# A fence ahead of the dense parts, parted in two, with the last retention tile's steps between the first output projections

**Profile.** How to read it: one execution, slowest core, us unless ns; L and a number is a source line. 1 busy time by engine, 2 the same in 40 slices (tenths; PEclk the granted TensorE clock), 3 DMA queues, 4 the chain that set the end, 5 groups by cost and what they waited for, 6 DMA issues and landing times.

```text
span 2177.9 us, 39097 instructions; the slowest of 8 cores (2162.2 to 2177.9 us)
## 1 busy us (share of the span) xinstructions
PE 1782.8 (82%) x10788; PEld 826.3 (38%) x10788; DVE 1314.1 (60%) x2711; ACT 1438.5 (66%) x2330; POOL 221.9 (10%) x243
## 2 busy tenths in 40 slices
PE   6899688788886787888888878898787878868895
PEld 3454344444433243434333333333333323325442
DVE  2233366656665436686868356675835564666797
ACT  1222243257667686887977878898797888955562
POOL 1000000000000010121210001110000121100231
PEclk9999888789988898999999899999998899999997
DMA  9798664223215254455535203222420222144320
GB/s 170 142 177 199 120 125 89 51 53 68 47 31 137 100 112 115 115 141 143 150 111 170 71 2 119 78 78 68 163 80 1 97 78 78 68 166 163 142 101 40
DMA packets 59677, 226.60 MB, mean 104 GB/s; under 512 B 6912, under 2 KB 24912, under 8 KB 42576
## 3 DMA queue, kind: packets, MB, share of 16 engines
q0 software_dynamic: 20576, 100.00, 23.1%
q1 hardware_dynamic: 34544, 122.01, 15.8%
q10 hardware_dynamic: 4352, 2.10, 0.4%
HBM read 240.57 MB, written 51.25 MB: 134 GB/s over the span
## 4 chain that ended last, share of the span: by engine, by line
PE 42%; DVE 20%; ACT 16%; issue 14%; DMA 5%; DVEq 1%; ACTq 1%; POOL 0%; POOLq 0%; SPq 0%
PE PS L576 8%; PE PS L942 5%; ACT ARENA L1293 4%; PE PS L900 4%; PE PS L1085 3%; PE PS L934 3%; PE PS L904 3%; ACT ARENA L1289 3%; PE PS L587 2%; PE PS L883 2%; PE PS L919 2%; DVE ARENA L1957 2%; DVE ARENA L1952 2%; DVE ARENA L1972 2%; ACT ARENA L1489 1%
## 5 line engine op out<-in xcount | busy, mean ns | idle before, releaser
L1289 ACT ACTIVATE ARENA<-PS 128x1024 f32<-128x1024 f32 (+4 forms) x333 | 299.5, 899 | 146.5 <-PE PS L887 65.2
L942 PE MATMUL PS<-ARENA 128*128 128x512 bf16 (+2 forms) x1376 | 309.0, 374 | 42.2 <-DVE ARENA L1957 27.9
L1387 ACT ACTIVATE ARENA<-PS 128x1024 bf16<-128x1024 f32 (+3 forms) x320 | 287.5, 898 | 71.5 <-PE PS L904 63.9
L1293 ACT ACTIVATE ARENA<-ARENA 128x1024 bf16<-128x1024 f32 (+4 forms) x333 | 310.9, 934 | 1.5
L576 PE MATMUL PS<-ARENA 128*128 128x512 bf16 (+1 forms) x1096 | 275.0, 405 | 8.5 <-DVE ARENA L1668 4.4
L1812 DVE TENSOR_TENSOR ARENA<-ARENA 128x1024 bf16<-128x1024 bf16 (+3 forms) x288 | 175.5, 609 | 138.5 <-ACT ARENA L1293 101.3
L942 PEld LDWEIGHTS PS<-ARENA 128*128 128x128 bf16 x1376 | 130.3, 99 | 199.0 <-issue 67.3
L900 PE MATMUL PS<-ARENA,C 128*128 128x512 bf16 (+3 forms) x640 | 182.1, 368 | 12.9 <-ACT ARENA L1293 12.3
L883 PE MATMUL PS<-ARENA,KT 64*128 64x512 bf16 (+3 forms) x640 | 119.8, 368 | 87.4 <-ACT ARENA L1387 86.9
L2125 POOL TENSOR_TENSOR ARENA<-ARENA 128x512 f32<-128x512 f32 x88 | 138.5, 1574 | 431.6 <-DVE ARENA L1960 431.3
L904 PE MATMUL PS<-ARENA,C 128*128 128x512 bf16 (+3 forms) x608 | 169.9, 363 | 12.8 <-DVE ARENA L1812 12.7
(11 more groups left out here) (220 smaller groups left out, 2399.0 us busy)
## 6 DMA issues: line engine op xcount, KB each, us to landing
ARENA<-w_up SPq DMA_DIRECT2D x22, 1024.0 KB, 4.8
ARENA<-xu POOLq DMA_DIRECT2D x16, 1024.0 KB, 12.2
ARENA<-lnp POOLq DMA_DIRECT2D x24, 512.0 KB, 6.4
ARENA<-w_up POOLq DMA_DIRECT2D x11, 1024.0 KB, 8.7
w_up<-ARENA SPq DMA_DIRECT2D x11, 1024.0 KB, 4.8
ARENA<-xo POOLq DMA_DIRECT2D x16, 512.0 KB, 7.3
y_o<-ARENA POOLq DMA_DIRECT2D x16, 512.0 KB, 3.1
ARENA<-w_dn SPq DMA_DIRECT2D x8, 1024.0 KB, 4.8
```

Source lines behind the costliest of these rows:

```text
L942: ins = pe.matmul(PS[:, b, 0:n], wslot(*wkey)[:, kc, fc * 128:(fc + 1) * 128], XT[:, kc, c0:c0 + n], start=kc == 0, stop=kc == 7)
L1289: act.activation(out=EXPZ_of(z, rows), in_=z, func=AF.Exp, scale=0.125).then_inc(*mark("expz", *key))
L1293: act.activation(out=sp, in_=EXPZ_of(z, rows), func=AF.Ln, bias=1.0, scale=1.0).then_inc(*mark("sp", *key))
L1387: act.activation(out=ATT[it["x"]][:, :, it["q0"]:512], in_=z_of(it), func=AF.Exp, scale=0.125).then_inc(*read_mark("z", *it["job"]))
```

**Old kernel.**

| | before |
|---|---|
| median of 3 runs | 2179.16 us (2178.75 to 2214.79) |
| the profiled execution | 2179.49 us, span 2177.9 us on core 1; cores 2162.2 to 2177.9 |
| TensorE (PE) busy | 1782.8 us, 82% |
| ScalarE (ACT) busy | 1438.5 us, 66% |
| VectorE (DVE) busy | 1314.1 us, 60% |
| chain that ended last | PE 42%, DVE 20%, ACT 16%, issue 14%, DMA 5% |
| granted TensorE clock, cores | 0.924 to 0.930 |

**Reference program.**

```python
rq, rk, rv, rg, sq, sk, sv = jnp.split(x @ w_in, IN_SPLITS, axis=-1)
ro, ret_state = retention(rope(rq), rope(rk), rv, ret_s0, 64)     # 4 heads of 128
ro = ro * lax.rsqrt(jnp.mean(jnp.square(ro), -1, keepdims=True) + RMS_EPS)
ro = merge_heads(ro) * jax.nn.silu(rg)
so = merge_heads(stick_breaking_attention(sq, k_all, v_all, pos)) # 8 heads of 64
mix = jnp.concatenate([ro, so], axis=-1) @ w_o
x = layer_norm(DN_ALPHA * x + mix, ln1_g, ln1_b)
x = layer_norm(DN_ALPHA * x + memory_attention(x, mem_k, mem_v, w_q, w_om), ln2_g, ln2_b)
f, conv_state = conv_ffn(x, conv_past, w_up, conv_w, conv_b, w_down)
x = layer_norm(DN_ALPHA * x + f, ln3_g, ln3_b)
```

**Change tried.** The fence is parted. The first, `b`, waits for the last retention output alone; the second, `b2`, stands ahead of the first query projection of dense part 0 and waits for what `b` waited for. The tail steps leave the retention's list and stand one behind each of the first seven half projections (`wo`) of dense part 0. The four bare blocks are gone, so that the dense parts take 86, 87 and 87 blocks in place of 85, 85 and 86. The arena is laid out anew: what the projections and the first norm write lies in memory that is free after `b`. The loads of the memory keys and values and the copies to DRAM of part 0's weights other than `w_o` go behind `b2`.

```diff
+    OT = pb([128, 8, 128], BF16)
+    LNG, LNB = pb([128, D], F32), pb([128, D], F32)
+    XB = [pb([128, D], BF16) for i in range(2)]
+    d_pt = pb.at
+    PT = [pb([128, 8, 128], BF16) for _ in range(2)]
+    XT = pb([128, 8, 608], BF16)
+    assert a_ws + 24576 + 2048 >= a_own + 1024 and d_pt <= a_own + 14592 and pb.at <= a_own + 32768
     MKT, MV = pb([128, 8, 256], BF16), pb([128, 2, D], BF16)
     BND = pb([128, 44, 32], F32)
-    XB = [pb([128, D], BF16) for i in range(2)]
-    XT = pb([128, 8, 608], BF16)
...
-        for tok in (("mr2",), ("sq", 15), ("rr", 15), ("no", 15), ("roT", 15), ("mr3",), ("mr4",)):
-            yield TAIL, tok
-
-    FIRST, TAIL, SG = 4, 2, 0.8
+    def first_dense_work():
+        tail = [("mr2",), ("sq", 15), ("rr", 15), ("no", 15), ("roT", 15), ("mr3",), ("mr4",)]
+        for c, u in dense_units(0):
+            if u == ("q", 0):
+                yield 0, ("fb2",)
+            yield c, ("d", 0) + u
+            if u[0] == "wo" and tail:
+                yield 1, tail.pop(0)
+
+    FIRST, SG = 4, 0.8
...
-    for n, it in enumerate(range(k0, k0 + 4)):
-        PLAN += [("u", it), ("v", it)]
-    k0 += 4
     for s in range(3):
         k1 = k0 + (len(ITEMS) - k0) // (3 - s)
         assert k0 > SLOT_END[s] + 1 and (s < 2 or k1 == len(ITEMS))
-        PLAN += list(spread([(c, ("d", s) + u) for c, u in dense_units(s)], item_tokens(k0, k1)))
+        units = [(c, ("d", s) + u) for c, u in dense_units(s)] if s else list(first_dense_work())
+        PLAN += list(spread(units, item_tokens(k0, k1)))
         k0 = k1
...
         def fence_b():
-            fence(("b",), ("pe_end", "A"), ("act_end", "A"), ("sret",), ("srets0",), ("srets1",), ("mixr_out0", 14), ("mixr_out1", 15))
+            fence(("b",), ("pe_end", "ret", 7))
+
+        def fence_tail():
+            fence(("b2",), ("pe_end", "A"), ("act_end", "A"), ("sret",), ("srets0",), ("srets1",), ("mixr_out0", 14), ("mixr_out1", 15))
...
         def dense(s, kind, *a):
-            if kind != "wo" or a != (0, 0):
-                return
-            if s == 0:
-                sp.dma_start(out=MKT[:, :, :], in_=mkr).then_inc(*dma_mark("mkt"))
-                sp.dma_start(out=MV[:, :, :], in_=mvr).then_inc(*dma_mark("mvt"))
+            if kind == "wo" and a == (0, 0):
+                weights(s, lambda key: s or key[1] == "w_o")
+
+        def fence_tail():
+            sp.wait_ge(*after("fence", "b2"))
+            sp.dma_start(out=MKT[:, :, :], in_=mkr).then_inc(*dma_mark("mkt"))
+            sp.dma_start(out=MV[:, :, :], in_=mvr).then_inc(*dma_mark("mvt"))
+            weights(0, lambda key: key[1] != "w_o")
```

More of the change, by code:

```diff
@@ L265, in build_program @@
     QMT = piece(d_h, [128, 8, 608], BF16)
-    LNG, LNB = pb([128, D], F32), pb([128, D], F32)
     d_p = pb.at
     PF, PBF = pb([128, D], F32), [pb([128, D], BF16) for _ in range(2)]
-    PT, OT = [pb([128, 8, 128], BF16) for _ in range(2)], pb([128, 8, 128], BF16)
     pd = Place(d_p)
     CB = [[pd([128, 512], F32) for _ in range(2)] for _ in range(2)]
+    assert pd.at <= pb.at
+    pd = Place(d_pt)
     SA = [pd([128, 512], F32) for _ in range(2)]
+    pd = Place(a_ws + 24576)
     SAM, UHM, UHB = pd([128, 256], F32), pd([128, 4, 32], F32), pd([128, 4, 16], F32)
+    assert pd.at <= a_ws + 24576 + 2048
     CM = [[XB[x][:, wi * 512:(wi + 1) * 512].bitcast(F32) for wi in range(2)] for x in range(2)]
@@ L278, in build_program @@
     OTL = [OT, KT[:, 0, 0:1024].rearrange("p (a b) -> p a b", a=8)]
-    assert pb.at <= a_cv and pd.at <= a_cv
+    assert pb.at <= a_cv
     WL, WI, WB = [], {}, {}
@@ L1354, in fence_two @@
                 load_queries(0, c)
+        def fence_tail():
+            act.wait_ge(*after("fence", "b2"))
         def sb_softplus(k):
@@ L1494, in act_program @@
                "p2": project_second, "m2": mixed_second, "f2": fence_two, "kT": k_trans, "qT": q_trans, "sq": ret_squares, "rr": root, "roT": r_trans, "mr3": mixed_root, "mr4": mixed_trans, "own": own_sample,
-               "smp": sample, "hal": halo_sb, "sb": sb, "u": sb_step, "d": dense}
+               "smp": sample, "hal": halo_sb, "sb": sb, "u": sb_step, "fb2": fence_tail, "d": dense}
         for kind, *a in PLAN:
@@ L1978, in dve_program @@
                "p2": project_second, "m2": mixed_second, "f2": fence_two, "pq": project_query, "sc": ret_scores, "U": ret_update, "ro": ret_outputs, "rr": root, "no": ret_norm, "hl": ret_halo,
-               "mr1": mixed_scores, "mr2": mixed_outputs, "mr3": mixed_root, "fb": fence_b, "own": own_sample, "smp": sample, "hal": halo_sb, "sb": sb, "u": sb_step, "v": sb_last, "d": dense}
+               "mr1": mixed_scores, "mr2": mixed_outputs, "mr3": mixed_root, "fb": fence_b, "fb2": fence_tail, "own": own_sample, "smp": sample, "hal": halo_sb, "sb": sb, "u": sb_step, "v": sb_last, "d": dense}
         for kind, *a in PLAN:
@@ L2260, in dense, with fence_tail, weights @@
         def dense(s, kind, *a):
-            if kind != "wo" or a != (0, 0):
-                return
-            if s == 0:
-                sp.dma_start(out=MKT[:, :, :], in_=mkr).then_inc(*dma_mark("mkt"))
-                sp.dma_start(out=MV[:, :, :], in_=mvr).then_inc(*dma_mark("mvt"))
+            if kind == "wo" and a == (0, 0):
+                weights(s, lambda key: s or key[1] == "w_o")
+        def fence_tail():
+            sp.wait_ge(*after("fence", "b2"))
+            sp.dma_start(out=MKT[:, :, :], in_=mkr).then_inc(*dma_mark("mkt"))
+            sp.dma_start(out=MV[:, :, :], in_=mvr).then_inc(*dma_mark("mvt"))
+            weights(0, lambda key: key[1] != "w_o")
+        def weights(s, wanted):
             for key, i in WI.items():
-                if key[0] != s or key[1] == "cache":
+                if key[0] != s or key[1] == "cache" or not wanted(key):
                     continue
@@ L2283, in sp_program @@
                "p2": project_second, "m2": mixed_second, "pq": project_query, "no": ret_norm, "roT": r_trans, "hal": after_halo, "mr1": mixed_scores, "mr2": mixed_outputs,
-               "fb": fence_b, "d": dense}
+               "fb": fence_b, "fb2": fence_tail, "d": dense}
         for kind, *a in PLAN:
```

**Effect.** Change in run time: -0.16%.

The changed kernel takes 2177.36 us (median of 20 runs), the kernel before 2180.09 us (20 runs). The ratio of the two is 0.9984, with a 95% interval from 0.9976 to 0.9992: 3.5 us faster, a sixth of a per cent, clear of the measurement's spread. Some executions of either kernel run some per cent longer at a lower clock; the medians count them and the ratio leaves them out, which is why the medians lie only 2.7 us apart. The forecast was 2171.5 us, 7.7 us under the 2179.16 us that stood before it.

What follows compares the result with a forecast made beforehand. ScalarE was taken to pace the gap; filling it would save 10 us if TensorE limits the dense parts, 1 us if ScalarE does. Expecting 7 to 8 us back from 2179.16 us, it gave 2171.5 us, range 2159 to 2182.

Steps and rivals of the forecast that it cites:

- The two bounds: Dense parts taking the gap's work: 10 us saved if TensorE limits them, 1 us if ScalarE does; likely 7 to 8.
- The gap: Ten blocks behind the retention stretch, paced by ScalarE; TensorE busy 17.0 of 30 us there, to be filled with output projections.
- The two fences: Around dense part 0's projections: little cost, norm parameters wanted two projections later, last retention tile stored before the second fence.
- The failed step: Tail steps between dense part 0's projections: no cost in the likeliest sum, 7 us only in the slower case.
- the strongest way to the other side: Tail steps 7, late norm parameters 3, four added blocks 12 us, against 16 us from bare blocks: about +6 us, 2185 us.
- The thinner retention stretch: Retention work spread thinner over its 60 blocks: gains from the same 30 us, not counted twice.
- The price of a block: Work moved into the dense parts: 17.0 us of TensorE work at 0.85, or 3.1 us of ScalarE per block.
- the TensorE bound: If TensorE limits the dense parts, the gap's 17.0 us of work takes about 20 us in place of 30, 10 us less.
- The clock, a rival: Dense parts: a lower granted clock gives back whatever is filled, ratio 1.000; posed with the follow-up runs, no chance given.

**Why the prediction was right in its direction and its range, and where it missed.**

The prediction said: the gap behind the retention stretch is paced by ScalarE and will be filled; that is worth between 1 us (if ScalarE limits the dense parts) and 10 us (if TensorE does), likely 7 to 8; the fences cost little. The two bounds were said to pull about equally, which would give 5.5 us; no reason was given for the 7 to 8. 3.5 us came, from two effects that largely cancel, so that the time lies in the stated range is in part luck.

**The main cause, shown.** The kernel before ran four stick-breaking blocks bare, with nothing beside them, between the retention and the first dense part. Handing them to the dense parts gains some 10 us, and laying the seven last steps of the retention (the tail steps) between the first output projections loses most of it again. With the bare blocks taken out of the old kernel and nothing else changed, it took 0.9954 of the time before (95% interval 0.9937 to 0.9970), 10 us less. With the whole change but the tail steps put back into the retention's list it took 0.9943 (0.9928 to 0.9957). The change as made took 0.9984 (0.9976 to 0.9992). So the tail steps between the projections cost 0.0041 or 9 us of some 12 that the rest of the change gives. With the bare blocks still in place and the rest of the change made, the kernel took 1.0014 (0.9984 to 1.0044), too wide an interval to show such a cost there.

**The gap, right.** The gap was to be filled, and it was: from the last pass of block 60, the first behind the retention stretch, to VectorE's first read of a projection's result 17.1 us became 1.7. TensorE was busy 18.1 of 20 us from 710 to 730 us, where it had been 11.6 (core 1 in both).

**The two fences, right.** They were said to cost little. With the parted fence and the new layout, and the tail in its old place, the kernel took 0.9943, and with the old single fence 0.9954; the intervals overlap. The norm's parameters were to be wanted only two projections after their load: they came 1.1 us late on the slowest core and 2.2 us on core 3, and behind the single fence 3.9 us. At the second fence VectorE had no idle time on core 3.

**The failed step.** The likeliest sum had no term for the tail steps. The prediction named it, as the strongest way to the other side ("each can hold a projection or a block for about 1 us", 7 us in all), but put it at nothing in the likeliest case and gave no reason for that; that the change "removes little work" says nothing of what a moved chain holds up. It had the size nearly right: 9 us against 7. The first dense part took 444.2 us with the tail between its projections and 433.6 with the tail back in the retention, with the same 86 blocks in both. The mechanism is in part the one that it gave. Every engine takes its instructions in the order of the plan. The norm of the mixed rows goes ScalarE, VectorE, ScalarE, VectorE, TensorE, and on core 3 the three engines stood 2.56, 2.85 and 3.86 us in turn at that place, with projections, norms and blocks queued behind. But from the first projection's result to the first memory scores TensorE's idle time grew only from 10.8 to 16.3 us. Its busy time grew as well, from 68.7 to 74.6 us, at a granted clock of 0.91 in place of 0.96, and that stretch holds one block more. The prediction had no term for the tail's own work or for the clock; how much each takes stays open. In its old place, beside blocks that left TensorE and VectorE idle by 4 us and more in ten, no such cost shows: blocks 0 to 60 took 269.9 us with the seven steps among them and 270.9 without.

**The thinner retention stretch, wrong.** It was to share in the gain. It took 269.9 us before and 270.9 us after. At its end, where the retention's steps now stand, TensorE stood 4.33 us for a tile's norm and ScalarE 3.74 us for its transposes (core 0). With five of the tail steps in its list and two between the projections it took 262.2 us, for a reason that was not found; the first dense part then took 442.2 us, and the kernel (0.9945) was as fast as with all seven in the list.

**The price of a block, wrong in kind.** The prediction priced what it moved by engine rates: 17.0 us of TensorE work at 85%, or 3.1 us of ScalarE for each block. Runs show no such price. With eight blocks left out of the changed kernel's dense parts it took 0.9962 (0.9943 to 0.9981), 0.6 us for each at the middle of the interval. With eight bare blocks in place of four in the old kernel it was 7.6 us faster (0.9965, 0.9949 to 0.9980), although the four narrow blocks added 11.3 us to the gap: the dense parts, rid of 6.0 us of ScalarE's passes, became 17.4 us shorter. The old split, four bare blocks and 85, 85 and 86 in the dense parts, is slower than the splits on both its sides. That the gain of 10 us fits the TensorE bound is therefore no proof of it. What makes a split good was not found: where a block falls among the dense units moves together with their number, and with the size of the blocks in each part, and no run parted these.

**The clock, a rival that falls for the whole but not for the parts.** In the dense parts the granted clock was 0.950 before and 0.940 after, which looks like a gain given back. With only the bare blocks taken out it was 0.939, and that kernel was 0.3% faster than the changed one. Inside a part it is another matter. The second of the four dense parts took 377.9 to 378.9 us in the four kernels with 87 blocks in it, at clocks of 0.958 to 0.966, and 382.1 to 386.6 us in the four with 84 or 85 blocks, at 0.938 to 0.942. There the time goes with the clock and against the number of blocks. Which of the two sets the other is not shown, so the clock stays a rival for what a split gives.

The Trainium skill, page "Perfetto Trace Analysis", section "Optimization Strategy", says of regimes with different busiest engines that "performance may be improved by interleaving those regimes". The measurements here agree for the four bare blocks (0.9954 with them spread), but eight bare blocks beat four as well (0.9965), and for the tail steps they do not agree (9 us lost). A guess that fits, and that no run tests, is that what is spread must have its inputs ready, and not be a chain that comes back to the same engines.

**What to carry to other kernels.**

Before moving a chain of small steps into a busy stretch, give it a term in the sum, for its own work and for its crossings between engines: the seven steps here cost 9 us, and a single chain of them stopped three engines in turn. Leaving such a chain where the other engines are idle anyway, and moving only the independent blocks out of the gap, was the faster way here. When a change has two parts, run each alone: here deleting three lines gave 10 us, three times what the whole change gave. Compare stretches only when they hold the same work. Price work moved into a stretch that no single engine saturates by a run, not by a rate.

**What was not expected.**

The time of the old kernel is not monotone in the number of blocks that stand bare: none 0.9954, four 1, eight 0.9965, with intervals of at most 0.0017 to either side. Leaving out eight blocks of some 3.1 us of ScalarE each, 25 us of that engine, shortened the kernel by 4.8 us, with an interval that allows about nothing as well. A difference of 0.01 in the granted clock over the dense parts' 1,200 us (0.939 and 0.950, in the two kernels without bare blocks and with the tail in its old place) went with ratios of 0.9954 and 0.9943, which can't be told apart.
